# RWKV-7 and convolution layer on eight cores: one tile's triangular inverse spread over two slots, with seven projection pieces between the steps

## The edit

Of the inverse of tile i, the levels 2 and 4 stay in slot i; the levels 8 and 16 and the off-diagonal products go to slot i+1, where they alternate with levels 2 and 4 of the next tile. Chunk 0 of the recurrence stays in slot i+1, at its end, and chunk 1 goes to slot i+2. Seven pieces of projections remain (shares 17 to 18; one share is 0). B and K and V are transposed between q32 and d32, and the next tile's B and K are formed after that. L_T, L_T_off, U, U_T and Q have two buffers; a separate buffer for (1 - mu) x raw falls away, since ScalarE writes it into the mixed tile itself. The split of x and its squares move as well. There is one slot more at the end. The core of the diff (long rows of other engines left out; "b" is the level, "n" the tile, c is tile s-1, p is tile s-2):

```diff
@@ -583,7 +583,7 @@
 CONV = 12
 TAPS_EARLY = 3
 
-FILL_SHARES = (10, 10, 10, 10, 10, 10, 10, 10, 10, 10, 10, 10)
+FILL_SHARES = (17, 17, 17, 17, 17, 0, 17, 18)
...
-    if s == tiles:
-        return ["y0", "x00", "x01", "s0", "o0", "y1", "yT", "out0", "out1", "x10", "x11", "o1"]
-    steps = [("lora_w", e), ("lora_a", e), ("L", i), ("ak0", i), ("ak1", i), ("y0", c), ("bkT0", i), ("bkT1", i),
-             ("x00", c), ("x01", c), ("kk", e),
-             ("q2", i), ("s0", c), ("u2", i), ("y1", c), ("o0", own_c), ("q4", i), ("x10", c), ("x11", c), ("u4", i), ("q8", i),
-             ("s1", c and s < tiles), ("o1", own_c), ("mean", s == CONV + 1), ("var", s == CONV + 7), ("ar0", own_i), ("yT", own_y), ("u8", i), ("ar1", own_i), ("q16", i), ("vT", i),
-             ("rs", s % 2 and 0 <= (s + 3) // 2 < tiles // 2), ("bonus", own_i), ("u16", i), ("q32", i), ("d32", i)]
+    e, i, c, p = (0 <= s + 1 < tiles), (0 <= s < tiles), (0 <= s - 1 < tiles), (0 <= s - 2 < tiles)
+    own_i, own_c, own_p, own_y = i and s >= first_own, c and s - 1 >= first_own, p and s - 2 >= first_own, first_own <= s - 3 < tiles
+    if s == tiles + 1:
+        return ["y1", "x10", "x11", "out0", "out1", "o1", "yT"]
+    steps = [("lora_w", e), ("lora_a", e), ("L", i), ("ak0", i), ("ak1", i),
+             ("q2", i), ("q8", c), ("y1", p), ("u2", i), ("u8", c), ("x10", p), ("x11", p),
+             ("q4", i), ("q16", c), ("kk", e), ("s1", p and s - 2 < tiles - 1), ("o1", own_p),
+             ("ar0", own_i), ("ar1", own_i), ("yT", own_y),
+             ("u4", i), ("u16", c), ("y0", c), ("mean", s == CONV + 1), ("var", s == CONV + 7),
+             ("q32", c), ("bkT0", i), ("bkT1", i), ("vT", i), ("d32", c), ("bonus", own_i),
+             ("x00", c), ("x01", c), ("s0", c), ("rs", s % 2 and 0 <= (s + 3) // 2 < tiles // 2), ("o0", own_c)]
     return [name for name, there in steps if there]
 
 
...
-    LD = sb("L_T", [P, NH, QB])
-    LO = sb("L_T_off", [P, NH, QB])
-    U = sb("U", [P, NH, QB])
+    LD = sb("L_T", [P, 2, NH, QB])
+    LO = sb("L_T_off", [P, 2, NH, QB])
+    U = sb("U", [P, 2, NH, QB])
     U0T = sb("U_T_first", [P, NH, QB])
-    UT = sb("U_T", [P, NH, QB])
+    UT = sb("U_T", [P, 2, NH, QB])
     IT = sb("inverse_T", [P, 2, NH, CH])
-    Q = sb("Q", [P, NH, QB // 2])
-    QO = sb("Q_off", [P, NH, QB])
+    Q = sb("Q", [P, 2, NH, QB // 2])
...
-            act.activation(keep[:, g % 2], raw[:, g % 2], ACT.Copy, scale=mq[:, o:o + 1])
+            if m >= 2 and o <= NP:
+
+                act.wait_ge(k0_ready, 2 * m - 2)
+                act.wait_ge(km_ready, 2 * m - 2)
+                ring.wait_filled(act, ("lora_a", 2 * m - 4))
+            if m >= 2 and o > NP:
+                ring.wait_filled(act, ("vT", 2 * m - 3))
+            act.activation(mix[:, m % 2, o], raw[:, g % 2], ACT.Copy, scale=mq[:, o:o + 1])
             act.activation(past[:, g % 2], raw[:, g % 2], ACT.Copy, scale=mu[:, o:o + 1]).then_inc(keep_ready, 1)
...
+            if has_p:
+                keep_state(1)
+            if s % 2 == 0 and 2 <= m < blocks:
+                low(m)
+            hook(3)
             if has_e:
                 pool.wait_ge(rhs_ready, e + 1)
                 if e >= 1:
                     pool.wait_ge(L_ready, e)
                 pool.tensor_tensor(LM[:], over(cst("sooner"), NH), bc(rhs[:, e % 2].rearrange("p c a -> p (c a)"), QB),
                                    MUL).then_inc(LM_ready, 1)
-            hook(2)
-            if has_c:
-                keep_state(0)
-            hook(3)
             hook(4)
-            hook(5)
-            if has_e and not own_tile(s):
+            if has_e:
                 form_BK()
-            hook(6)
-            m = (s + 4) // 2
-            if s % 2 == 0 and 2 <= m < blocks:
-                low(m)
...
+            fill(0)
+            level_q(2, i)
+            level_q(8, c)
+            if has_p:
+                form_y(1)
+            fill(1)
+            level_u(2, i)
+            level_u(8, c)
+            if has_p:
+                form_x(1)
+            fill(2)
+            level_q(4, i)
+            level_q(16, c)
+            if has_e:
+                pe.wait_ge(sq_ready, e + 1)
+                ring.before_fill(pe, ("kk", s))
+                for b in range(NP):
+                    for ck in range(2):
+                        last = pe.matmul(ring[("kk", s)][mine(ck), 2 * b:2 * b + 2], sq[:, b, ck * CH:(ck + 1) * CH], cst("sel2"),
+                                         start=True, stop=True)
+                ring.filled(last, ("kk", s))
+            if has_p:
+                form_state(1)
+            if own_tile(p):
+                for par in range(2):
+                    ring.wait_drained(pe, (f"x1{par}", s))
+                own_outputs(1, s)
+            fill(3)
+            if own_tile(i):
+                for ck in range(2):
+                    own_products(ck, s)
+            if 0 <= u < OWN_TILES:
+                turn_o(s)
+            level_u(4, i)
+            level_u(16, c)
+            if has_c:
+                form_y(0)
             if s in (CONV + 1, CONV + 7):
                 step = "mean" if s == CONV + 1 else "var"
                 pe.wait_ge(csum_ready, 1 if s == CONV + 1 else 2)
                 ring.before_fill(pe, (step, s))
                 ring.filled(pe.matmul(ring[(step, s)][:], cst("ones"), tmp[0], start=True, stop=True), (step, s))
-            fill(7)
-            level_u(8)
-            if own_tile(i):
-                own_products(1, s)
-            fill(8)
-            level_q(16)
+            fill(4)
+            off_q()
+            if has_i:
+                for ck in range(2):
+                    ring.before_fill(pe, (f"bkT{ck}", s))
+                    for b in range(NP):
+                        last = pe.transpose(ring.pairs((f"bkT{ck}", s))[:, b], BK[:, b, ck * P:(ck + 1) * P], cst("ident"))
+                    ring.filled(last, (f"bkT{ck}", s))
             if has_i:
 
                 wait_mixed(pe, i, 2 * NP)
                 ring.before_fill(pe, ("vT", s))
                 vv = mixed_units(U_V, i, NP)
-                for p in range(NP):
-                    last = pe.transpose(ring.pairs(("vT", s))[:, p], vv[:, p], cst("ident"))
+                for b in range(NP):
+                    last = pe.transpose(ring.pairs(("vT", s))[:, b], vv[:, b], cst("ident"))
                 ring.filled(last, ("vT", s))
+            off_d()
+            fill(5)
+            if own_tile(i):
+                pe.wait_ge(rk_ready, i - first_own + 1)
+                pe.wait_ge(rk1_ready, 1)
+                ring.before_fill(pe, ("bonus", s))
+                for b in range(NP):
+                    last = pe.matmul(ring.pairs(("bonus", s))[:, b], rk1[:, b], rkm[:, b], start=True, stop=True)
+                ring.filled(last, ("bonus", s))
+            fill(6)
+            if has_c:
+                form_x(0)
+            fill(7)
+            if has_c:
+                form_state(0)
             if ("rs", s) in ring.at:
                 m = (s + 3) // 2
                 pe.wait_ge(rs_ready, 2 * m + 2)
...
```

More of the change, by code:

```diff
@@ L631, in state_phase @@
     first_own = BEFORE // TT
-    first_slot, last_slot = -4, tiles + 1
+    first_slot, last_slot = -4, tiles + 2
     slots = range(first_slot, last_slot + 1)
@@ L791, in out_bank @@
             return [acc[:, ct] for ct in range(2)]
-        return [ring[(f"out{ct}", tiles)][:] for ct in range(2)]
+        return [ring[(f"out{ct}", tiles + 1)][:] for ct in range(2)]
     def units_in(s):
@@ L1010, in slot @@
                 last.then_inc(AS_ready, 1)
[L1011 to L1015, removed]
             hook(1)
+            if s == first_slot + 2 or s % 2 == 0 and 2 <= m < blocks:
+                split_x()
             if has_e:
@@ L1075, in affine @@
                 ring.drained(last, ("yT", s))
[L1077 to L1083, removed]
+            if has_c:
+                take_y(0)
+                act.wait_ge(turned_high, 2 * (c + 1))
+                if c >= 2:
+                    ring.wait_filled(act, ("x11", s - 1))
+                act.activation(IT[:, c % 2, :, 0:QB], UT[:, c % 2], ACT.Copy, scale=cst("sides")[:, 0:1])
+                act.activation(IT[:, c % 2, :, QB:], UT[:, c % 2], ACT.Copy, scale=cst("sides")[:, 1:2]).then_inc(diag_ready, 1)
@@ new lines, in slot @@
+            hook(4)
+            conv_step(s)
+            if own_tile(p):
+                act.wait_ge(cen_ready, p - first_own + 1)
+                if p > first_own:
+                    act.wait_ge(sq_summed, p - first_own)
+                act.activation(osq[:], O[:, p % 2], ACT.Square).then_inc(osq_ready, 1)
+            if u in (1, 2):
+                square_out(u - 1)
+                out_std(u - 1)
+            hook(5)
+            if has_e:
+                act.wait_ge(W_ready, e + 1)
+                if e >= 3:
+                    act.wait_ge(S_ready, 2 * (e - 2))
+                    act.wait_ge(S_kept, 2 * (e - 2))
```

(186 more changed lines are left out.)

525 lines of the change are left out of this document (187 added, 338 removed).

## The computation

```python
h = rmsnorm(x, pre_g)
p = h @ w_in                                  # shifted parts r, k, v, z, two low-rank inputs; then u, gate, z of the convolution
ps = token_shift(p[..., :N_SHIFT], mu_shift)  # p + (previous token's p - p) * mu
w_log = -softplus(-(w0 + tanh(wd) @ w_up)) - 0.5;  decay = exp(-exp(w_log))
a = sigmoid(a0 + ad @ a_up)
kk = normalised k * k_k per head;  k = k * (1 + (a - 1) * k_a)
# per head, one 64x64 state, token after token
sa = state @ (-kk_t)
state = state * w_t + outer(sa, kk_t * a_t) + outer(v_t, k_t)
o_t = state @ r_t
o = group_norm(o) + sum(r * k * r_k) * v
y_rwkv = o * silu(z_r)
y_conv = silu(layer_norm(causal_depthwise_conv(u * sigmoid(gt), 31 taps))) * silu(z_c)
x = x + rmsnorm(concat(y_rwkv, y_conv) @ w_out, post_g)
```

## The kernel as it stood

| | before |
|---|---|
| median of 3 runs | 1311.11 us (1310.79 to 1311.9) |
| the profiled execution, its own time | 1305.21 us |
| its span (slowest core; all: 1292.7 to 1303.4) | 1303.4 us |
| TensorE matmul busy | 1204.0 us (92%) |
| TensorE weight load busy | 1064.2 us (82%) |
| VectorE, ScalarE, GpSimd busy | 880.5, 719.6, 596.9 us |
| mean granted clock of the slowest core | 0.979 |
| chain that ended last | PE 69%, DVE 19%, issue 6%, ACT 5% |

### One profiled run, no edit

How to read it: one execution, slowest core, us unless ns; L and a number is a source line. 1 busy time by engine, 2 the same in 40 slices (tenths; PEclk the granted TensorE clock), 3 DMA queues, 4 the chain that set the end, 5 groups by cost and what they waited for, 6 DMA issues and landing times.

```text
span 1303.4 us, 68619 instructions; the slowest of 8 cores (1292.7 to 1303.4 us)
## 1 busy us (share of the span) xinstructions
PE 1204.0 (92%) x30884; PEld 1064.2 (82%) x30884; DVE 880.5 (68%) x1983; ACT 719.6 (55%) x1685; POOL 596.9 (46%) x872
## 2 busy tenths in 40 slices
PE   4999989999999999999999998999999999998897
PEld 3988988888888888888888888888888888986653
DVE  4899676778686867676666665776665657666542
ACT  4333367566566565655666665657666566545231
POOL 2444265464646464545363645363636364444011
PEclk8999989999999999999999999999999999999899
DMA  6424311020102020202010201010202020241101
GB/s 193 166 104 140 121 66 68 4 69 4 68 4 69 4 69 4 68 4 68 4 68 5 68 5 68 5 68 5 69 4 101 4 69 12 60 133 52 35 28 39
DMA packets 18707, 71.36 MB, mean 55 GB/s; under 512 B 2032, under 2 KB 2160, under 8 KB 16368
## 3 DMA queue, kind: packets, MB, share of 16 engines
q1 hardware_dynamic: 18416, 66.97, 15.1%
HBM read 61.72 MB, written 5.24 MB: 51 GB/s over the span
## 4 chain that ended last, share of the span: by engine, by line
PE 69%; DVE 19%; issue 6%; ACT 5%; POOL 1%; DMA 1%; DVEq 0%; SPq 0%; ACTq 0%; POOLq 0%
PE b_acc L1701 26%; PE b_banks L548 7%; PE b_banks L1823 6%; PE b_banks L1838 5%; PE b_banks L1807 5%; DVE b_X_V L1562 4%; PE b_banks L1885 2%; PE b_banks L1909 2%; PE b_acc L1750 2%; PE b_banks L1923 2%; PE b_acc L1738 2%; PE b_banks L2025 1%; DVE b_A_Ak L1530 1%; PE b_banks L1851 1%; PE b_banks L1864 1%
## 5 line engine op out<-in xcount | busy, mean ns | idle before, releaser
L1701 PE MATMUL b_acc<-b_x_hi,b_w_hi 128*128 128x256 f32 x1152 | 336.1, 292 | 4.5 <-DVE b_raw L1372 2.5
L1701 PE MATMUL b_acc<-b_x_hi,b_w_lo 128*128 128x256 f32 x1152 | 336.2, 292 | 0.0
L1701 PE MATMUL b_acc<-b_x_lo,b_w_hi 128*128 128x256 f32 x1152 | 334.5, 293 | 0.8 <-issue 0.8
L914 ACT ACTIVATE b_keep<-b_raw,b_mu 128x256 f32<-128x256 f32 x144 | 73.2, 508 | 284.8 <-DVE b_raw L1372 283.7
L1701 PEld LDWEIGHTS b_acc<-b_x_hi,b_w_hi 128*128 128x128 f32 x1152 | 219.0, 190 | 8.6 <-DVE b_raw L1372 2.9
L1701 PEld LDWEIGHTS b_acc<-b_x_hi,b_w_lo 128*128 128x128 f32 x1152 | 219.0, 190 | 5.8 <-issue 1.4
L1701 PEld LDWEIGHTS b_acc<-b_x_lo,b_w_hi 128*128 128x128 f32 x1152 | 217.9, 190 | 6.2 <-issue 1.6
L1147 POOL COPY b_carry<-b_raw 128x1 f32<-128x1 f32 x144 | 35.3, 245 | 291.5 <-ACT b_raw L915 290.4
L1218 POOL TENSOR_TENSOR b_k_mod<-b_k_mod,b_mix 128x512 f32<-128x512 f32 x32 | 41.3, 1290 | 176.9 <-DVE b_log_W L1539 174.4
L1372 DVE TENSOR_TENSOR b_raw<-b_acc,b_rs 128x256 f32<-128x256 f32 x144 | 60.2, 418 | 76.2 <-PE b_acc L1701 74.8
L1823 PEld LDWEIGHTS b_banks<-b_U,b_L_T 32*32 32x32 f32 x8192 | 81.6, 106 | 31.1 <-DVE b_U L1593 9.3
(11 more groups left out here) (224 smaller groups left out, 2896.8 us busy)
## 6 DMA issues: line engine op xcount, KB each, us to landing
b_xT<-in_xT_seen SPq DMA_DIRECT2D x16, 1024.0 KB, 4.9
b_xT<-in_x_seen SPq DMA_DIRECT2D x15, 1024.0 KB, 5.3
a_w<-in_w_units SPq DMA_DIRECT2D x20, 512.0 KB, 5.2
b_mix<-in_w_prefix SPq DMA_DIRECT2D x8, 576.0 KB, 5.7
a_xT<-in_xT_own SPq DMA_DIRECT2D x4, 544.0 KB, 7.9
own_mix<-a_mix SPq DMA_DIRECT2D x8, 256.0 KB, 2.3
b_ow_conv<-in_w_out SPq DMA_DIRECT2D x2, 1024.0 KB, 5.4
b_ow_gated<-in_w_out SPq DMA_DIRECT2D x2, 1024.0 KB, 5.0
```

What stands on the lines that cost most here:

```text
L914: act.activation(keep[:, g % 2], raw[:, g % 2], ACT.Copy, scale=mq[:, o:o + 1])
L1701: last = pe.matmul(pj[g % 2], w[:, o, kb], x[:, m % 2, kb], start=kb == 0 and n == first_term, stop=kb == KB - 1 and n == last_term)
```

## Expected

The prediction took TensorE to bound the kernel between 600 and 1000 us, its matmuls reordered but not reduced. Its terms: 1311 - 15 (returns) - 30 (waits) + 8 (B and K) + 7 (end) = 1281 us, range 1260 to 1303.

## On the chip

Run time went up by 6.4%.

The changed kernel takes 1397.57 us (median of 4, 1391.8 to 1415.29) against 1311.51 us: ratio 1.0636, 95% interval 1.0572 to 1.07. It is slower by 6.4%, outside the range and on the other side. Their mean is 1392.0 us, where it is 1380.1 to 1384.3 us in the three other executions, so the sums for the changed kernel are some 10 us too high.

What follows compares the result with a forecast made beforehand.

Steps and rivals of the forecast that it cites:

- Bound of the loop: 600 to 1000 us: TensorE's matmuls cover 188 to 189 of each 200 us; idle 1.8 us a slot, waiting on evictions.
- Waits: Level products: pieces of about 20 matmuls (2.5 us) and another tile's level remove 1.0 of 1.8 us idle, 30 us off.
- Returns to large tiles: Projections after small tiles: about ten returns a slot, 0.2 us each, become eight; with fewer entries, 15 us off.
- three terms for the loop: Loop slots: 15 us off for returns to full tiles, 30 off for waits, 8 on for B and K.
- Late B and K on GpSimd: B and K, behind late transposes and eight x_lo splits, up to 1 us late in even slots: 8 us added.
- strongest way to the other side: GpSimd queue delays B and K 3 us in even slots (48 us), waits saved halve: about 1328 us; slower overall 0.10.
- End of the kernel: Last tile: half its inverse falls in one more slot with few projections to cover latency, 7 us added.

## Looking back

### Why the prediction was wrong

**Main cause.** TensorE can't run faster than its instructions come, and the changed order makes this limit bite; the prediction put it at nothing. The numbers that show it: with four heads' columns to one matmul in the levels 8 and 16 (12,288 instructions and 48 instruction transfers fewer, the same output columns, three of four heads' own weights left out) the changed order took 1240.39 us and the old order 1257.9 us (0.9596 of 1310.81), where with all instructions they had taken 1397.57 and 1311.51 us. The same edit, made in both orders, turns the sign. The other way round, 8192 more instructions in the old order cost 152 to 156 us, for at most 45 us of array time.

**Bound of the loop: the step that failed.** The prediction read the kernel as bound by TensorE's matmuls, with 1.8 us of idle time a slot that it took for waits on the last product's evictions. Busy time hid the second limit: the old order already had 22.0 us of stops that end just behind an instruction transfer, between 250 and 1200 us; the changed one has 67.7 us. A sign stood in the view that the prediction had read: of the 23 us of TensorE's idle time from 600 to 1000 us, the rows it quoted (X and V, B and K, U) explain 9.9 us, and 9.0 us had the releaser "issue".

**Waits: right in kind, mis-sized.** The prediction took 30 us off for waits on other engines, with a piece of about 20 projections (2.5 us) behind each level; the pieces are of 17 and 14 (2.19 and 1.84 us). The stops that don't follow an instruction transfer fell by 17 us, from 28.1 to 10.9, and no product waited for B and K. What is left of them is x of chunk 0, which waits for VectorE's copy of the inverse (10.0 of 10.4 us in the loop). But total idle in the 26 slots of the loop rose from 43.1 to 74.5 us, since the stops for instructions came in their place. With the fewer instructions, idle is 44.6 us in the old order and 26.9 us in the changed one.

**Returns to large tiles: right, a little small.** The prediction took 15 us off for fewer changes between small and full tiles. Projections at the full clock went from 139 to 132 ns each: about 2808 x 7 ns = 20 us in the loop. With the fewer instructions, where the supply hardly limits, the changed order's loop is 44 us shorter than the old one's (762.9 against 806.6). The prediction's three terms for the loop (15 and 30 off, 8 on) give 37 us for its 30 or so slots: about right for a kernel that isn't short of instructions.

**Clock: not in the prediction.** The time of matmuls begun at 1.2 GHz rose from 9.8 to 117.0 us in the loop. Projections there take 228 ns instead of 132, so 345 of them cost 33 us; with the other products, each by its own two durations, about 43 us more than before. The fall comes behind the stops: behind one of 2.17 us seventeen projections took 3.88 us, where 2.19 is their time at 2.4 GHz. And it goes with them: with fewer instructions the changed order's mean clock was 0.966 to 0.974 on the cores of the profiled execution, with all of them 0.904 to 0.935. The Trainium skill ("TensorE: Matmul & The Clock Gate", section "HAM oscillation — how this bites in real kernels") describes waits between stretches of matmuls that let the clock fall again and again; the traces agree, with stops for instructions in the place of waits for data. So the loop's sum is 31 us idle, 43 us half clock, minus 20 us for returns: 54 of the 56 us measured.

**Late B and K on GpSimd: mis-sized.** The prediction took 8 us, since B and K are formed behind the late transposes and behind GpSimd's eight splits of x_lo. The splits did get longer, 0.850 us each where it had reckoned with 0.771. But from 600 to 1000 us no TensorE wait names B and K, and in the whole loop no stop over 0.1 us stands at the first products of L, which need them; GpSimd itself waited for the transposes (28.9 us in 6 slots). The cost was nothing that the trace shows. The strongest way to the other side that was named, B and K late by 3 us, isn't what happened either; its sum is 1311 - 15 - 15 + 48 = 1329 us, and 1336 with the 7 us for the end, not 1328.

**End of the kernel: right in kind, mis-sized by a factor of 3 to 5.** The prediction took 7 us for the extra slot. From slot 28 on the changed kernel takes 234.7 us against 199.0. From slot 31 to the end (medians of eight cores) 88.2 became 119.7 us, with idle from 4.8 to 18.0 us and time at the half clock from about 10 to 29 us. It isn't the supply of instructions alone: with fewer of them the part from slot 28 on was still 20 us longer (210.8 against 190.9). Half of the last inverse, and the second chunk of the last tile, stand where few projections are left to cover them. No run undid this part by itself.

**Why the changed order runs short with the same instructions.** This is read from the traces. Transfers never begin closer than 3.21 us to each other, in any of the eight kernels; at 257 records each that is about 830 in 10.4 us. The densest 10.4 us of the loop hold 818 records in the old order, 968 in the changed one, 743 and 732 with fewer instructions (changed, old). In a pair of levels two groups of 64 matmuls stand side by side and then one piece, where before each group had a piece; the sparse stretch around B, K, V, x and the state then leaves the queue unused (a twentieth of the transfers come over 8.1 us apart, before 6.6). Cut the instructions into blocks of 256 at the places where the stops stand, and take the time of each block without the stop at its end, between 250 and 1200 us on the eight cores. In the changed order 144 blocks took under 2 us, and 141 of them ended in a stop over 0.1 us, of 1.8 us in the mean; of the 839 that took 3.5 us or more, 104 did. The old order has no block under 2 us; of its 283 blocks of 2 to 3.25 us 139 ended in a stop, of 0.3 us in the mean. So one block that is used up well inside the 3.2 us in which the next one comes is enough for a stop, whatever the mean rate. A transfer begins when TensorE is at the earliest 144 instructions past 256 times the transfer's number, and the first instruction that it brings stands at 444. So, as an estimate from these counts, no more than about 300 instructions are asked for ahead.

**What stays open.** No run evens the order out and so gets the time back with all instructions. Two attempts did not help: half a piece between the two groups of a pair gave 1397.31 us, although stops behind transfers fell to 38.9 us (densest stretch 903), and more projections among the levels with fewer before them gave 1413.63 us (954), with 9.3 us of waits for U back. What sets the 3.21 us was not measured, and the 36 us at the end were not taken apart.

### What to carry to other kernels

Count TensorE's instructions per microsecond, not only its busy time: here, with thousands of 32x32 products of 10 ns, about 257 instructions per 3.2 us was the ceiling, and the old order stood right under it. Stops that the profile puts down to "issue", that cut a group in its middle and end at a fixed distance behind a packet of the instruction queue, are this limit; fewer, wider matmuls lift it, and a reordering that takes waits away can then pay. A stop called "issue" at the first matmul of a group, with no such packet before it, can be a wait for another engine, as it was for x here: look at what the other engines finished just before. A deeper pipeline is paid at the end, where nothing is left to cover it: look at the last slots by themselves.

### What the runs showed of the hardware

- One instruction transfer of 16 KB took 0.9 to 1.3 us in the stretch read, TensorE went on 1.2 to 1.6 us behind its landing, and two of them began at least 3.21 us apart in every kernel. 421 of 423 such stops of the changed kernel stand at the same place in the count of 256 instructions.
- One instruction too many cost about 19 ns (155 us / 8192) in a kernel at this limit, clock loss included, although a small product takes 10 to 11 ns for its weight load and matmul together. One instruction fewer gave 13 ns in the changed order (157 us / 12,288) and 4 ns in the old one (53 us / 12,288), the array time saved included.
- Stops of 0.8 to 2.2 us were followed by time at 1.2 GHz that cost about as much as the stops themselves: 43 us in the loop, where the stops behind transfers had grown by 46 us (22.0 to 67.7, between 250 and 1200 us).
